# Moving the write-back of the projection weights to the sync engine's queue, with padded weight rows, state copies on VectorE and a two-part last norm

## The chip, the cores and the metric

The kernel runs on the 8 cores of one Trainium2 chip. Each core runs the same program on its own share of the data, with no exchange between cores. The metric is the device time of the slowest core in microseconds, as the median of several executions; the profile is one more execution, recorded by the hardware profiler, and it is shown for its slowest core (core 3). Engines are named PE (TensorE), DVE (VectorE), ACT (ScalarE), POOL (GpSimd) and SP (the sync engine, which only issues DMAs here).

## The reference

One inference step of one layer, on a prompt batch of 4 x 4096 frames and a batch of 32 x 64 frames of running streams, with model width 1024:

```
h = rms_norm(x);  gB, gC, xA, xL, gL = split(h @ w_in)     # w_in: 1024 x 2560
outA = gB * causal_conv3(gC * xA)
c    = causal_conv4(xL) + b
r, i = sigmoid(block_diag(c, wa) + ba), sigmoid(block_diag(c, wx) + bx)
a    = exp(-8 r softplus(a_param))
h_t  = a_t h_{t-1} + sqrt(1 - a_t^2) (i_t c_t)             # sequential in time
outB = h * gelu(gL)
x = x + concat(outA, outB) @ w_out
x = x + relu(rms_norm(x) @ w_up)^2 @ w_down                # 1024 x 4096 x 1024
y = rms_norm(x)
```

Besides y, the last inputs of both convolutions and the last recurrent state are outputs. All inputs are fp32 in DRAM.

## The kernel before

**Work of a core.** A core computes 2048 prompt frames (half of one stream) as four tiles of 512 frames, M0 to M3, and 256 frames of running streams as one tile S. Because the second half of a stream needs the recurrent state of the first, every core also runs four lean tiles L0 to L3 over the first half, only through the recurrence. The order of the recurrence is L0, L1, S, L2, L3, M0, M1, M2, M3.

**Weights.** The weights lie in DRAM as `wall`, 84 chunks of 128 x 1024 fp32: chunks 0 to 19 are the input projection, 20 to 51 the up matrix and 52 to 83 the down matrix. POOL issues casting DMAs (line 103, which is the line of every DMA). The 20 projection chunks are cast straight into SBUF, four into upper slots of `ring` and sixteen into `uT` (which later holds the activations of the wide matrices); L tiles, S and M0 use them there. The other 64 chunks are cast from DRAM to DRAM, into the bf16 scratch `wscr`. Later each matmul group that needs a chunk has it loaded from `wscr` into a ring slot by SP (`PER`); the ring has 4 slots at first, 8 after M0's projection, and 8 more in `uS` once S is done. M1 to M3 need the projection chunks too, so `g_back` writes the 20 chunks from SBUF to `wscr`: it waits in the plan until all 20 projections of M0 are placed, and ACT issues the 20 DMAs, with up to 20 under way.

**Order.** Each engine has one in-order list of instructions. The lists are made when the kernel is built, by a list scheduler (`Weaver`): strands of work are generators with a priority, and the scheduler always places the instruction that could start first by its own model of durations, DMA landing times (`_emit`) and buffers. A waiting DMA or instruction holds all that is behind it in its list. For casts the model allows six under way (`PACE`) and counts 5.8 us per unit `mb`.

**State copies.** In `g_mb`, one pass of mixer B for one of four channel groups c: the three last inputs of the convolution are copied from `halx` into `xb` before the projection is evicted; after the convolution the new last three go back to `halx`; the recurrence is a scan on DVE (line 815) and its last column goes to `h0_p`, the initial value of the next tile's scan. These three copies run on POOL, the engine that issues the casts. `g_ma` is one pass of mixer A.

**The wide matrices.** `g_mlp` runs the 32 up chunks (line 963; `g_relu` squares on DVE or POOL) and the down chunks in two column halves (line 987). For M3's second half the four row blocks are finished one after the other (lines 975 and 980), so that only the last block's ending is uncovered. `g_epi` adds a half to x; after the second half it takes the sum of squares over 1024 columns (ACT), the reciprocal root (ACT, ACT), scales (DVE, `sb_xsl` L506) and stores 512 KB through POOL's queue. Line 495 is the helper of all ACT activations, 498 of tensor-tensor, 502 of tensor-scalar, 506 of scalar-tensor-tensor, 511 of copies. Lines 711 and 715 are the projections from SBUF and from the ring, 916 the output projection, 642 the transposes of a norm.

Of the kernel before, what the change touches and what calls it, by code (L numbers as in the profile page):

```python
# [11 lines left out]
D = 1024  # L12
# [4 lines left out]
GK1 = GK0 * 0.044715  # L17
PAR_COLS = 156

class Buf:  # L20
# [169 lines left out]
class Weaver:  # L190
# [110 lines left out]
    def _emit(self, s, st):  # L301
        r = s.req
        if r[0] == "op":
            _, eng, dur, fns, rd_, wr_, ring = r
            if ring is not None:
                slot_b, scr, issue, land = self._ring_times(ring)
                self.t["sp"], self.t["hw"] = issue, land
                slot_b.tw = land
                ap, buf = ring["load"]()
                fns = fns(ap)  # L310
                rd_ = list(rd_) + [buf]
            self.S.group(eng, fns, rd_, wr_)
            end = st + dur
            self.t[eng] = end - self.OVER.get(eng, 0.0)
            for b in rd_:
                b.tr = max(b.tr, end)
            for b in wr_:
                b.tw = end
        else:
            _, q, out, in_, rd_, wr_, pool, mb, kw = r  # L320
            self.S.dma(q, out, in_, rd_, wr_, pool, **kw)
            ch = {"pool": "sw", "sp": "hw", "act": "hx"}[q]
            self.t[q] = st + (0.7 if q == "pool" else 0.06)
            at = max(self.t[q] + 2.0, self.t[ch])
            land = at + (mb * 5.8 if pool == "cv" else mb * 3.6 * self._share(ch, at) + 3.0)
            self.t[ch] = land - (0.0 if pool == "cv" else 3.0)
            self.landed.setdefault(pool, []).append(land)
            for b in rd_:
                b.tr = max(b.tr, land)
            for b in wr_:  # L330
                b.tw = land
# [18 lines left out]
def build_program():  # L350
# [9 lines left out]
    flag_d = din("flag", [128, 2])  # L360
    wall = din("wall", [NCHUNK, 128, 1024])
    wout_d = din("wout", [128, 8 * 1024])
# [7 lines left out]
    with ExitStack() as es:  # L370
        S = Sched(nc, es)
        for name, n in (("ring", 16), ("x", 8), ("cv", 24), ("wb", 20), ("par", 6), ("st", 8), ("sto", 2)):
            S.dma_pool(name, n)
# [154 lines left out]
        def g_back(oc):  # L528
            ap, bufs = first[oc]
            yield tok("projM0", 20)  # L530
            yield DMA("act", wscr[oc], ap, bufs, [scr_b[oc]], "wb", 0.26)

        def g_conv(order):
            for chunk in order:
                if chunk < CH_UP:
                    ap, bufs = first[chunk]
                    yield DMA("pool", ap, wall[chunk], [], bufs, "cv", 0.52)
                    W.spawn(g_back(chunk), 400)
                else:
                    yield DMA("pool", wscr[chunk], wall[chunk], [], [scr_b[chunk]], "cv", 0.52)  # L540
                if chunk == 15:
# [42 lines left out]
        def mk_tile(name, kind, src, row0, N, Sq, prio, ydst=None, yrow0=0, fix=None, last=False):  # L584
# [3 lines left out]
            t.lean = kind == "L"  # L588
            t.xs, t.h1, t.h2 = {}, None, None
            t.hw = 256 if kind == "S" else 512  # L590
            return t
# [141 lines left out]
        def g_gl(t, c, T, N):  # L733
            (b,) = yield get(P_bank)
            yield proj(t, 16 + c, b, N)
            W.mark("proj" + t.name)
            yield CP("act", 0.54 * (N + 200) / 712, T["gl"][:, 0:N], bank_ap(b, N), [bank_b[b]], [T["b_gl"]])
            W.put(P_bank, [b])
# [6 lines left out]
        def g_mb(t, c, q):  # L745
# [4 lines left out]
            if Sq == 1:  # L750
                yield CP("pool", 0.4, T["xb"][:, 0:3], halx[:, 3 * c:3 * c + 3], [halx_b[c]], [xbb])
            else:
                yield CP("pool", 0.4, xb3[:, :, 0:3], stT3[:, c, 8:20].rearrange("p (s k) -> p s k", k=3), [par_b], [xbb])
            (b,) = yield get(P_bank)
            yield proj(t, 12 + c, b, N)
            W.mark("proj" + t.name)
            if t.lean:
                yield tok("rs" + t.name)
# [13 lines left out]
            if Sq == 1:  # L772
                yield CP("pool", 0.4, halx[:, 3 * c:3 * c + 3], T["xb"][:, L:L + 3], [xbb], [halx_b[c]])
                if t.fix == "mask":
# [37 lines left out]
            if Sq == 1:  # L812
                if t.kind == "M" or t is not Ls[0]:
                    yield tok(("h0", c), chain_pos[t.name])
                yield OP("dve", 1.35, lambda e: e.tensor_tensor_scan(out=h, data0=a, data1=i_, initial=h0_p[:, c:c + 1], op0=ALU.mult,
                                                                     op1=ALU.add), [T["b_a"], T["b_i"], h0_b[c]], [T["b_xc"]])
                yield CP("pool", 0.36, h0_p[:, c:c + 1], h[:, L - 1:L], [T["b_xc"]], [h0_b[c]])
                if t.fix == "mask":
# [21 lines left out]
        def g_ma(t, c, q):  # L840
# [11 lines left out]
            yield proj(t, 8 + c, bX, N)  # L852
            W.mark("proj" + t.name)
            tA, ya = A["tA"][:, 0:N], A["ya"][:, 0:N]
            yield CP("act", 0.54 * f, tA, bank_ap(bX, N), [bank_b[bX]], [A["b_tA"]])
            W.put(P_bank, [bX])
            (bC,) = yield get(P_bank)
            yield proj(t, 4 + c, bC, N)
            W.mark("proj" + t.name)
            yield TT("dve", 0.6 * f, pb3[:, :, 2:2 + L], v3(bank_ap(bC, N), Sq), v3(tA, Sq), ALU.mult, [bank_b[bC], A["b_tA"]], [pbb])  # L860
            W.put(P_bank, [bC])
# [3 lines left out]
            yield proj(t, c, bB, N)  # L865
            W.mark("proj" + t.name)
            for k in (1, 2):
                yield STT(0.8 * f, ya3, pb3[:, :, k:k + L], caw[:, 4 * k + c:4 * k + c + 1], ya3, ALU.mult, ALU.add,
# [129 lines left out]
        def g_epi(t, j, b, half):  # L998
# [4 lines left out]
            W.put(P_bank, [b])  # L1003
            W.mark(("ep", t.name, j))
            if half == 0:
                return
# [95 lines left out]
```

How the kernel before makes its waits and increments, by code:

```python
            def f(e):  # L139
                for waits, fns, inc in self.prog[name]:
                    for k, v in waits:
                        e.wait_ge(self.sem[k], v)
                    ins = None
                    for fn in fns:
                        ins = fn(e)
                    if inc is not None:
                        ins.then_inc(self.sem[inc[0]], inc[1])
```

## Time and profile before

| | |
|---|---|
| Median of 3 runs | 976.19 us (975.68 to 979.18) |
| Profiled execution, its own time | 975.16 us |
| Its span, first to last instruction, core 3 | 973.6 us |
| Spans of the eight cores | 954.0 to 973.6 us |
| PE busy | 836.7 us, 86% of the span |
| DVE, ACT, POOL busy | 485.2, 447.4, 206.4 us |
| DMA moved | 159.71 MB; HBM read 168.38 MB, written 31.52 MB |

Times within the profile are microseconds from the start of the span. In a timeline row, the bracket at the end gives the idle time of the engine just before the row and what released it. A "share" of a DMA queue is the time that its packets took, as a share of 16 DMA engines over the window. Queue q0 carries the DMAs that POOL issues, q1 those of SP and q10 those of ACT. PEclk is TensorE's granted clock as a fraction of 2.4 GHz, mixed over the stretch from its two levels of 1.2 and 2.4 GHz.

### The profile page before, as it was taken

What the parts mean: (1) busy time and instruction counts of PE and PEld (TensorE: products, weight loads), DVE (VectorE), ACT (ScalarE), POOL (GpSimd) and SP (SyncE); (2) the same over time, 40 slices, a digit from 0 to 9 for tenths busy, and PEclk for the clock granted to TensorE, in tenths of its full rate; (3) what the DMA queues carried; (4) which work ended last, traced back from release to release, by engine and by line L of the source; (5) the groups of instructions that cost most, each with busy time, mean ns of one, the idle gap of its engine ahead of it and who ended that gap; (6) DMA issues with size and microseconds to landing.
All of it is one profiled execution on the core that took longest, in us unless ns stands there. A gap on an engine that the chain in (4) does not pass through costs nothing.

```text
span 973.6 us, 14675 instructions; the slowest of 8 cores (954.0 to 973.6 us)
## 1 busy us (share of the span) xinstructions
PE 836.7 (86%) x4136; PEld 399.5 (41%) x4136; DVE 485.2 (50%) x741; ACT 447.4 (46%) x808; POOL 206.4 (21%) x379
## 2 busy tenths in 40 slices
PE   4666685679733999999999999999989999999994
PEld 1223433444311444444444444444444444444441
DVE  3697865579822669531214477540456646131021
ACT  3788765858813367422104586210548602043011
POOL 3122233545310014201003313000322200032000
PEclk9898887979976999999999999999999999999997
DMA  9999788899999555428847744334865415575521
GB/s 227 231 195 172 109 140 165 174 172 156 149 158 283 154 140 152 141 76 239 280 143 234 230 143 146 112 97 152 256 190 146 124 51 179 153 240 152 153 80 65
DMA packets 70815, 159.71 MB, mean 164 GB/s; under 512 B 9040, under 2 KB 9168, under 8 KB 68688
## 3 DMA queue, kind: packets, MB, share of 16 engines
q1 hardware_dynamic: 55008, 99.70, 34.9%
q0 software_dynamic: 8240, 33.82, 21.2%
q10 hardware_dynamic: 7488, 25.25, 9.0%
q8 instruction: 35, 0.57, 0.2%
q14 instruction: 44, 0.36, 0.1%
HBM read 168.38 MB, written 31.52 MB: 205 GB/s over the span
## 4 chain that ended last, share of the span: by engine, by line
PE 65%; DMA 12%; issue 7%; DVE 6%; ACT 6%; ACTq 3%; POOL 0%; DVEq 0%; POOLq 0%; SPq 0%
PE ps L963 19%; PE ps L987 19%; PE ps L715 9%; PE ps L916 6%; DMA sb_ring<-wscr 6%; PE ps L711 4%; ACT sb_t_rig L495 3%; DMA sb_xsl<-xp 3%; ACTq L103 3%; PE ps L980 2%; DVE sb_t_xc L506 1%; DMA sb_xsl<-xl 1%; PE ps L642 1%; PE ps L665 1%; PE ps L786 1%
## 5 line engine op out<-in xcount | busy, mean ns | idle before, releaser
L963 PE MATMUL ps<-sb_hT,sb_ring 128*128 128x512 bf16 (+1 forms) x896 | 179.9, 357 | 21.7 <-DMA sb_ring<-wscr 21.2
L495 ACT ACTIVATE sb_junk<-sb_xsl 128x1024 bf16<-128x1024 f32 x54 | 56.9, 1054 | 255.8 <-DVE sb_xsl L498 245.7
L498 POOL TENSOR_TENSOR sb_uT<-sb_rl 128x512 bf16<-128x512 bf16 x64 | 74.0, 1156 | 387.0 <-ACT sb_stat L495 195.1
L495 ACT ACTIVATE sb_rl<-ps 128x512 bf16<-128x512 f32 (+1 forms) x160 | 88.2, 552 | 126.2 <-PE ps L963 124.9
L498 DVE TENSOR_TENSOR sb_xsl<-ps,sb_xsl 128x512 f32<-128x512 f32 (+1 forms) x55 | 44.9, 852 | 188.9 <-PE ps L987 119.9
L963 PEld LDWEIGHTS ps<-sb_hT,sb_ring 128*128 128x128 bf16 x896 | 89.1, 100 | 106.6 <-issue 25.0
L987 PE MATMUL ps<-sb_uS,sb_uT 128*128 128x512 bf16 x472 | 104.8, 379 | 2.0 <-DVE sb_xsl L498 1.9
L987 PE MATMUL ps<-sb_ring,sb_uT 128*128 128x512 bf16 x424 | 94.1, 379 | 0.0
L963 PE MATMUL ps<-sb_hT,sb_uS 128*128 128x512 bf16 x384 | 85.8, 379 | 0.0
L506 DVE SCALAR_TENSOR_TENSOR sb_t_xc<-sb_t_xb,sb_par,sb_t_xc 128x512 f32<-128x512 f32 (+1 forms) x108 | 78.5, 740 | 12.8 <-ACT sb_t_xc L495 11.9
L495 ACT ACTIVATE sb_t_rig<-sb_t_rig 128x512 f32<-128x512 f32 (+2 forms) x92 | 62.0, 686 | 37.7 <-issue 23.0
L498 DVE TENSOR_TENSOR sb_uT<-sb_rl 128x512 bf16<-128x512 bf16 x64 | 27.3, 427 | 95.2 <-ACT sb_rl L495 86.2
L495 ACT ACTIVATE sb_t_rig<-sb_t_rig,sb_cst 128x1536 f32<-128x1536 f32 (+3 forms) x72 | 71.5, 1004 | 2.5 <-DVE sb_t_rig L502 0.9
L715 PE MATMUL ps<-sb_hT,sb_ring 128*128 128x512 bf16 x312 | 72.2, 379 | 0.1
L987 PEld LDWEIGHTS ps<-sb_uS,sb_uT 128*128 128x128 bf16 x472 | 45.9, 98 | 57.5 <-issue 3.0
L916 PE MATMUL ps<-sb_wout,sb_mix 128*128 128x512 bf16 x288 | 65.5, 388 | 0.0
L987 PEld LDWEIGHTS ps<-sb_ring,sb_uT 128*128 128x128 bf16 x424 | 41.3, 98 | 48.8 <-issue 0.2
L642 PE MATMUL ps<-sb_identb,sb_hb 128*128 128x128 bf16 x288 | 21.5, 221 | 39.3 <-ACT sb_t_rig L495 31.4
L963 PEld LDWEIGHTS ps<-sb_hT,sb_uS 128*128 128x128 bf16 x384 | 37.3, 98 | 43.6
L665 PE MATMUL ps<-sb_xsl,sb_gfb 128*128 128x512 f32 x64 | 37.7, 728 | 20.3 <-ACT sb_xsl L495 20.3
L495 ACT ACTIVATE sb_t_rig<-ps,sb_der 128x512 f32<-128x512 f32 (+1 forms) x72 | 47.1, 661 | 16.8 <-PE ps L786 16.4
L711 PE MATMUL ps<-sb_hT,sb_uT 128*128 128x256 bf16 (+2 forms) x320 | 50.0, 298 | 5.2 <-DVE sb_hT L498 2.4
(97 smaller groups left out, 1041.0 us busy)
## 6 DMA issues: line engine op xcount, KB each, us to landing
sb_ring<-wscr SPq DMA_DIRECT2D x244, 256.0 KB, 2.9
sb_uS<-wscr SPq DMA_DIRECT2D x136, 256.0 KB, 2.8
wscr<-wall POOLq DMA_DIRECT2D x64, 256.0 KB, 8.2
sb_xsl<-xp ACTq DMA_DIRECT2D x19, 512.0 KB, 8.6
sb_xsl<-xl ACTq DMA_DIRECT2D x8, 1024.0 KB, 12.6
yp<-sb_xsl POOLq DMA_DIRECT2D x16, 512.0 KB, 5.9
sb_uT<-wall POOLq DMA_DIRECT2D x16, 256.0 KB, 30.8
wscr<-sb_uT ACTq DMA_DIRECT2D x16, 256.0 KB, 18.9
```

Source lines behind the costliest of these rows:

```text
L103: self.prog[q].append((waits, [lambda e: e.dma_start(out=out, in_=in_, **kw)], (k, 16)))
L495: return OP("act", dur, lambda e: e.activation(out=out, in_=in_, func=func, **kw), rd_, wr_)
L498: return OP(eng, dur, lambda e: e.tensor_tensor(out=out, in0=in0, in1=in1, op=op), rd_, wr_)
L506: return OP("dve", dur, lambda e: e.scalar_tensor_tensor(out=out, in0=in0, scalar=scalar, in1=in1, op0=op0, op1=op1), rd_, wr_)
L642: yield PE(0.55, [lambda e, kc=kc: e.transpose(out=pb[:, kc * 128:(kc + 1) * 128], in_=hb_ap[:, kc * 128:(kc + 1) * 128], identity=identb[ ...
L665: yield PE(2 * 1.2, [lambda e, i=i, hf=hf, u=u, ks=ks, b=b: e.matmul(out=bank_ap(b), lhsT=onesf, rhs=xap(ks[i])[:, hf * 512:(hf + 1) * 512 ...
L711: lambda e, kc=kc: e.matmul(out=bank_ap(b, N), lhsT=ap[:, kc * 128:(kc + 1) * 128], rhs=h_ap(t, False, kc, col0, N), start=(kc == 0), stop ...
L715: lambda e, kc=kc: e.matmul(out=bank_ap(b, N), lhsT=slot[:, kc * 128:(kc + 1) * 128], rhs=h_ap(t, False, kc, col0, N), start=(kc == 0), st ...
L916: yield PE(4 * 0.217, [lambda e, kc=kc, half=half, b=b, j=j: e.matmul(out=bank_ap(b), lhsT=mix[:, kc * 512 + j * 128:kc * 512 + (j + 1) * ...
L963: lambda e, kc=kc: e.matmul(out=bank_ap(b, N), lhsT=slot[:, kc * 128:(kc + 1) * 128], rhs=h_ap(t, True, kc, 0, N), start=(kc == 0), stop=( ...
L980: yield PE(32 * 0.217, [lambda e, kc=kc, j=j, bs=bs: e.matmul(out=bank_ap(bs[j]), lhsT=u_ap(t, kc, j * 128, 128), rhs=held[kc // 2][:, (kc ...
L987: lambda e, i=i, j=j: e.matmul(out=bank_ap(bs[j]), lhsT=u_ap(t, 2 * kp + i, j * 128, 128), rhs=slot[:, i * 512:(i + 1) * 512], start=(kp = ...
```

## The change

Four edits. (1) Each write-back of a projection chunk is placed as soon as M0's projection with that chunk is placed, and SP issues it instead of ACT, with at most 8 under way instead of 20. (2) The rows of `wall` are padded from 1024 to 1040 fp32 values in DRAM; casts read 1024 of them; the scheduler counts 5.0 instead of 5.8 for a cast. (3) Three state copies per mixer-B pass of the L and M tiles run on DVE instead of POOL. (4) For tile M3 the final norm takes its sum of squares per column half: the first half's right after that half is added, the second at the end; the scaling and the store are done in two halves of 512 columns, the stores issued by SP.

```diff
+WPAD = 1040
-            land = at + (mb * 5.8 if pool == "cv" else mb * 3.6 * self._share(ch, at) + 3.0)
+            land = at + (mb * 5.0 if pool == "cv" else mb * 3.6 * self._share(ch, at) + 3.0)
-    wall = din("wall", [NCHUNK, 128, 1024])
+    wall = din("wall", [NCHUNK, 128, WPAD])
-        for name, n in (("ring", 16), ("x", 8), ("cv", 24), ("wb", 20), ("par", 6), ("st", 8), ("sto", 2)):
+        for name, n in (("ring", 16), ("x", 8), ("cv", 24), ("wb", 8), ("par", 6), ("st", 8), ("stx", 8), ("sto", 2)):
         def g_back(oc):
             ap, bufs = first[oc]
-            yield tok("projM0", 20)
-            yield DMA("act", wscr[oc], ap, bufs, [scr_b[oc]], "wb", 0.26)
+            yield tok(("used", oc))
+            yield DMA("sp", wscr[oc], ap, bufs, [scr_b[oc]], "wb", 0.26)
-                    yield DMA("pool", ap, wall[chunk], [], bufs, "cv", 0.52)
+                    yield DMA("pool", ap, wall[chunk, :, 0:1024], [], bufs, "cv", 0.52)
-                    yield DMA("pool", wscr[chunk], wall[chunk], [], [scr_b[chunk]], "cv", 0.52)
+                    yield DMA("pool", wscr[chunk], wall[chunk, :, 0:1024], [], [scr_b[chunk]], "cv", 0.52)
 # after each of the 20 projections of M0 (g_gl, g_mb, g_ma), with its own chunk number
+            if t is Ms[0]:
+                W.mark(("used", 16 + c))
 # g_mb
-                yield CP("pool", 0.4, T["xb"][:, 0:3], halx[:, 3 * c:3 * c + 3], [halx_b[c]], [xbb])
+                yield CP("dve", 0.15, T["xb"][:, 0:3], halx[:, 3 * c:3 * c + 3], [halx_b[c]], [xbb])
-                yield CP("pool", 0.4, halx[:, 3 * c:3 * c + 3], T["xb"][:, L:L + 3], [xbb], [halx_b[c]])
+                yield CP("dve", 0.15, halx[:, 3 * c:3 * c + 3], T["xb"][:, L:L + 3], [xbb], [halx_b[c]])
-                yield CP("pool", 0.36, h0_p[:, c:c + 1], h[:, L - 1:L], [T["b_xc"]], [h0_b[c]])
+                yield CP("dve", 0.15, h0_p[:, c:c + 1], h[:, L - 1:L], [T["b_xc"]], [h0_b[c]])
 # g_epi, after a half has been added to x
+            if t is Ms[3]:
+                if half == 0:
+                    (t.st[j],) = yield get(P_stat)
+                ks = t.st[j]
+                ...
+                if half == 0:
+                    yield ACT(0.9, junk[:, 0:512], xh, AF.Square, [x_buf], [sbf, junk_b], accum_out=c1)
+                    yield TS("dve", 0.2, c0, c1, 1.0 / D, EPS, ALU.mult, ALU.add, [sbf], [sbf])
+                    return
+                yield ACT(0.9, junk[:, 0:512], xh, AF.Square, [x_buf], [sbf, junk_b], accum_out=c1)
+                yield ACT(0.3, c1, c1, AF.Ln, [sbf], [sbf], scale=1.0 / D, bias=c0)
+                yield ACT(0.21, c2, c1, AF.Exp, [sbf], [sbf], scale=-0.5)
+                for hf in (0, 1):
+                    xf = x_ap[:, hf * 512:(hf + 1) * 512]
+                    ob = Buf("yo")
+                    yield STT(0.75, xf, xf, c2, gfb[:, hf * 512:(hf + 1) * 512], ALU.mult, ALU.mult, [x_buf, sbf, gfb_b], [ob])
+                    yield DMA("sp", t.ydst[...], xf, [ob], [], "stx", 0.26)
+                return
```

## Rows read from the trace of the kernel before

**Rows 1.** The page: PE busy, and PE and DMA in 40 slices.

```profile
PE 836.7 (86%) x4136; PEld 399.5 (41%) x4136; DVE 485.2 (50%) x741; ACT 447.4 (46%) x808; POOL 206.4 (21%) x379
...
PE   4666685679733999999999999999989999999994
...
DMA  9999788899999555428847744334865415575521
```

**Rows 2.** Stretches of the span, busy time of each engine in each.

```profile
core 3: us, PE busy (x) PEld busy (x) DVE busy (x) ACT busy (x) POOL busy (x), PEclk, DMA share, GB/s
50.00:137.00 87.00, 61.87 (x273) 32.39 (x274) 69.58 (x147) 70.50 (x122) 23.41 (x68) 0.84 0.90 156
137.00:276.00 139.00, 105.92 (x667) 60.35 (x665) 99.81 (x153) 96.27 (x178) 56.54 (x107) 0.90 0.93 158
276.00:307.00 31.00, 0.00 (x0) 0.03 (x1) 6.80 (x11) 7.37 (x11) 3.12 (x6) 0.58 1.03 259
307.00:325.00 18.00, 18.00 (x90) 8.65 (x91) 9.57 (x11) 4.94 (x12) 2.18 (x8) 0.88 0.53 119
...
486.00:959.00 473.00, 468.07 (x2260) 215.04 (x2258) 193.96 (x264) 171.90 (x324) 79.77 (x115) 1.00 0.51 155
```

**Rows 3.** Timeline, 262 to 312 us: start, duration, engine, idle before.

```profile
275.87 22.58 ACTq L103 DMA_DIRECT2D wscr<-sb_uT  x16
...
298.56 0.63 ACT L495 ACTIVATE sb_t_rig<-sb_t_rig 128x512 f32<-128x512 f32 x1 [23.04 <-issue]
...
307.00 1.01 PE L642 MATMUL ps<-sb_identb,sb_hb 128*128 128x128 bf16 x8 [31.38 <-ACT sb_t_rig L495]
```

**Rows 4.** Chain that ended last: the longest of the sixteen issues from 275.87 us.

```profile
281.36 5.72 ACTq L103
```

**Rows 5.** Waits of PE, 137 to 276 us: total, times, longest.

```profile
PE ps L963 <- DMA sb_ring<-wscr: 21.2, 8, 8.2
PE ps L987 <- DMA sb_ring<-wscr: 5.2, 1, 5.2
```

**Rows 6.** DMA queues and issues, 137 to 276 us.

```profile
q0 software_dynamic: 1283, 10.39, 60.1%
q1 hardware_dynamic: 5904, 10.54, 27.6%
...
sb_ring<-wscr SPq DMA_DIRECT2D x40, 256.0 KB, 6.9
wscr<-wall POOLq DMA_DIRECT2D x38, 256.0 KB, 8.2
```

**Rows 7.** DMA queue q0, 28 to 44 us: packets, MB, share.

```profile
q0 software_dynamic: 905, 1.65, 66.6%
```

**Rows 8.** DMA queue q10, 276 to 281 us and 298 to 307 us.

```profile
q10 hardware_dynamic: 679, 1.32, 106.3%
...
q10 hardware_dynamic: 1199, 2.19, 67.3%
```

**Rows 9.** Forms on POOL: busy and mean ns, idle before them.

```profile
L511 POOL COPY sb_h_p<-sb_t_xc 128x1 f32<-128x1 f32 x32 | 13.6, 425 | 123.1 <-DVE sb_t_xc L815 123.1
L511 POOL COPY sb_halx<-sb_t_xb 128x3 f32<-128x3 f32 x32 | 11.6, 365 | 36.5 <-DVE sb_t_xb L498 24.5 <-DVE sb_t_xb L511 11.9
```

**Rows 10.** Forms on DVE: busy and mean ns, idle before them.

```profile
L506 DVE SCALAR_TENSOR_TENSOR sb_t_rig<-sb_t_rig 128x512 f32<-128x512 f32 x32 | 22.6, 706 | 33.4 <-ACT sb_t_rig L495 28.9 <-ACT sb_stat L495 4.4
...
L502 DVE TENSOR_SCALAR sb_h_p<-sb_h_p,sb_flagt 128x1 f32<-128x1 f32 x4 | 0.8, 206 | 0.3 <-POOL sb_h_p L511 0.3
```

**Rows 11.** Timeline, 955 to 974 us, after the last matmul.

```profile
959.40 0.69 DVE L498 TENSOR_TENSOR sb_xsl<-ps,sb_xsl 128x512 f32<-128x512 f32 x1 [2.90 <-PE ps L980]
960.19 1.06 ACT L495 ACTIVATE sb_junk<-sb_xsl 128x1024 bf16<-128x1024 f32 x1 [5.08 <-DVE sb_xsl L498]
...
962.12 1.28 DVE L506 SCALAR_TENSOR_TENSOR sb_xsl<-sb_xsl,sb_stat,sb_gfb 128x1024 f32<-128x1024 f32 x1 [2.02 <-ACT sb_stat L495]
964.02 0.53 POOL L103 DMA_DIRECT2D yp<-sb_xsl  x1 [6.08 <-DVE sb_xsl L506]
```

More of the change, by code:

```diff
@@ L589, in mk_tile @@
             t.xs, t.h1, t.h2 = {}, None, None
+            t.st = {}
             t.hw = 256 if kind == "S" else 512
@@ L756, in g_mb @@
             W.mark("proj" + t.name)
+            if t is Ms[0]:
+                W.mark(("used", 12 + c))
             if t.lean:
@@ L853, in g_ma @@
             W.mark("proj" + t.name)
+            if t is Ms[0]:
+                W.mark(("used", 8 + c))
             tA, ya = A["tA"][:, 0:N], A["ya"][:, 0:N]
@@ L859, in g_ma @@
             W.mark("proj" + t.name)
+            if t is Ms[0]:
+                W.mark(("used", 4 + c))
             yield TT("dve", 0.6 * f, pb3[:, :, 2:2 + L], v3(bank_ap(bC, N), Sq), v3(tA, Sq), ALU.mult, [bank_b[bC], A["b_tA"]], [pbb])
@@ L866, in g_ma @@
             W.mark("proj" + t.name)
+            if t is Ms[0]:
+                W.mark(("used", c))
             for k in (1, 2):
@@ L1004, in g_epi @@
             W.mark(("ep", t.name, j))
+            if t is Ms[3]:
+                if half == 0:
+                    (t.st[j],) = yield get(P_stat)
+                ks = t.st[j]
+                sbf = stat_b[ks]
+                c0, c1, c2 = (stat[:, 3 * ks + q:3 * ks + q + 1] for q in range(3))
+                if half == 0:
[9 more added lines that the diff above has]
+                    yield STT(0.75, xf, xf, c2, gfb[:, hf * 512:(hf + 1) * 512], ALU.mult, ALU.mult, [x_buf, sbf, gfb_b], [ob])
+                    yield DMA("sp", t.ydst[t.yrow0 + j * 128:t.yrow0 + (j + 1) * 128, hf * 512:(hf + 1) * 512], xf, [ob], [], "stx", 0.26)
+                    out_events.append(S.last_dma)
+                return
             if half == 0:
@@ L1065 @@
     shared = {
-        "wall": f(wall), "wout": f(f(w_out[0]).reshape(8, 128, 1024).transpose(1, 0, 2).reshape(128, 8192)),
+        "wall": f(np.pad(wall, ((0, 0), (0, 0), (0, WPAD - 1024)))), "wout": f(f(w_out[0]).reshape(8, 128, 1024).transpose(1, 0, 2).reshape(128, 8192)),
         "wbd": f(wbd.reshape(8, 128, 128).transpose(1, 0, 2).reshape(128, 1024)), "gf": f(norm_f_g),
```

## Prediction

> **What bounds the kernel now.** I read the page first, then the span cut into stretches, then within each stretch what PE waits for. The page gives PE 86% of the span, and its 40 slices show two halves of a different kind: nines from about a third of the span on, fours to eights before it, with DMA at eight to nine tenths there [rows 1]. The stretches make that exact. From 486 to 959 us PE is busy 468.07 of 473 us at the full clock with the DMA engines half used [rows 2]: nothing but less PE work helps there. Before 325 us there are three different stretches.
>
> From 276 to 307 us PE does nothing at all [rows 2]. The timeline shows why: at 275.87 us ACT starts to issue sixteen write-backs one behind the other, which takes it 22.58 us. Only at 298.56 us does it take up the activation that M0's recurrence needs, and PE, whose list has that result's consumers in front, starts again at 307.00 after 31.38 us of idle time [rows 3]. An issue costs 0.4 to 0.9 us while the queue takes it; one of these held ACT for 5.72 us [rows 4]. So the stall is neither ACT's compute nor a data dependence on the write-backs: it is an in-order engine standing at a DMA queue that doesn't accept more. Meanwhile the DMA engines are completely used (share 1.03) [rows 2].
>
> From 137 to 276 us PE is busy 105.92 of 139 us with the DMA engines at 0.93 [rows 2]. 26.4 us of the 33 idle ones are waits for a chunk that SP loads from the scratch [rows 5]. In that stretch the casts take 60.1% of the DMA engines, the ring loads 27.6% for as many bytes, and a ring load of 256 KB takes 6.9 us to land [rows 6]. This stretch is bound by the DMA engines as much as by PE.
>
> From 50 to 137 us DVE and ACT are busy 69.58 and 70.50 of 87 us [rows 2]: the recurrent chains bound it.
>
> **The change, part by part.** The sum starts from the profiled execution, 975.2 us, which is its 973.6 us of span and 1.6 around it; the median of the runs is 976.2, so 1.0 is added at the end.
>
> *Write-backs.* They leave ACT's list, and with them the whole stall: −31.4 us [rows 3]. A part of it could remain only if another wait stands behind it. ACT's activations of that chain need eight or nine microseconds (298.56 to 307), and they were there in any case: without the issues they would have run from 275.9, at the same time as PE's waiting work on the ring. I take them as covered, because PE has S's down chunks to do; if they aren't, 8.4 of the 31.4 us stay. PE's clock was 0.58 in the idle stretch and 0.88 on average in the 18 us after it [rows 2]; those 18.0 us of matmuls would take 15.8 at the full clock: −2.2 us. A clock already full gives nothing; the bound is 0.
>
> The DMA work doesn't vanish. 20 write-backs are 20 x 128 = 2560 packets of 2 KB. In two windows that are nearly all write-backs, 679 packets took all engines for 5 us (5 x 16 / 679 = 0.118 us each) and 1199 took 67.3% of 9 us (0.081 us each) [rows 8]: 2560 x 0.081 to 0.118 / 16 = 13 to 19 us of all engines, 16 taken. It now falls mostly into the stretch from 200 us on.
>
> *Padded rows.* A cast from DRAM to DRAM is now made of few, large packets: 1283 in the stretch for 38 casts are 34 each, so 8 KB written (16 KB read), and 60.1% x 139 x 16 / 1283 = 1.04 us per packet, or 2.2 us of all engines per chunk [rows 6]. With a gap behind each row it can't be taken as one run: I expect 128 packets of 2 KB written. The casts into SBUF have just that form: 905 packets in 16 us at 66.6% are 0.188 us each [rows 7], so 128 x 0.188 / 16 = 1.5 us per chunk. The trace has no DRAM-to-DRAM cast with such rows, so the bounds are 2.2 (no gain per byte) and 1.5. For 38 casts between 137 and 276 us that is 0 to 27 us of DMA time.
>
> DMA work of that stretch: 0.93 x 139 = 129 us now. With the write-backs and no gain by padding it is 129 + 16 = 145, 6 us more than the stretch has: +6. With the full gain it is 129 − 27 + 16 = 118, so the stretch could be up to 20 us shorter, as PE's 106 us allow: −20. Smaller packets should also give the ring loads a better share: now, where both queues have work, each packet of 2 KB that SP fetches stands beside cast packets ten times as long (0.10 against 1.04 us; 27.6% x 139 x 16 / 5904 = 0.104) [rows 6], and PE's waits are all for these loads [rows 5]. But DVE and ACT are busy 100 and 96 us there [rows 2], and the lists are fixed. I take −7, the middle of the bounds.
>
> The Trainium skill (DMA: Bandwidth & Descriptors, "Queues, rings and completion order") says that each DMA engine goes round its queues packet by packet. By it a queue's share goes with packet size, so the padding moves DMA time from casts to ring loads even if a byte costs the same; the trace agrees so far as q1 gets 27.6% against 60.1% for equal bytes [rows 6]. The same page ("How a descriptor splits into AXI transactions") speaks against the change: 4160-byte rows don't start at multiples of 256 bytes, and each row takes 17 transactions for 16. No trace here shows it; as an estimate from that page, 17/16 of 1.5 us is 0.1 us more per cast, which would take about 4 us off the 27.
>
> *Copies on DVE.* 3 x 32 copies leave POOL, where they take 425 and 365 ns and stand in front of casts for 123.1 and 36.5 us of waiting [rows 9]. On DVE the nearest row is an operation on one column per partition, 206 ns [rows 10]: 96 x 0.2 = 19 us of DVE in all. After 325 us it is hidden under PE. Before 276 us it is some 60 copies, 12 us, on an engine busy 80% of its time from 50 to 137 us and 72% after [rows 2]. Bounds 0 and +12; I take +2, since a DVE copy behind a DVE scan also drops a hop to POOL and back, and casts get issued without waiting behind copies. POOL's waits cost PE nothing now (the waits of that stretch are for ring loads), so I book no gain.
>
> *Last norm.* After the last matmul the row now goes 959.40 add, 960.19 square over 1024 columns (1.06 us), two small activations, 962.12 scaling (1.28), 964.02 the store [rows 11]. A square over 512 columns costs about 0.63, as the activation of that shape [rows 3]: −0.43. Scaling in two parts is 2 x 0.71 [rows 10], +0.14 until both are done. SP issues within some 0.1 us of its release where POOL took 0.6 (963.4 to 964.02), and half the bytes are under way earlier: −0.5 and −0.4. Sum −1.2 us, bounds −2 and 0. From the end of POOL's issue (964.55 us) to the end of the span at 973.6 are 9 us of landing and closing, of which I change nothing more.
>
> **Sum.** 975.2 − 31.4 − 2.2 − 7 + 2 − 1.2 = 935.4; with the 1.0 to the median 936.4, so 936 us.
>
> **The rivals.**
>
> *Main: the stall goes, the rest roughly balances:* 936, own range 924 to 951. Chance 0.62.
>
> *A. The DMA engines take much of it back.* The Trainium skill's same page ("Issuing engines are not separate DMA queues") says that the issuing engine saves only issue time. As a mechanism of this kernel: the 31 us stall ran at DMA share 1.03 [rows 2], so that work was done under it: 31 us of DMA work must be placed elsewhere, and from 137 to 276 us only 10 us are free. If padding gives nothing and PE must wait until it is done, 21 to 27 us come back: 936 + 7 + 21 = 964 (955 to 972). Against it: after 325 us half of the DMA time is free, and S's down chunks can go there. Chance 0.16.
>
> *B. More is gained.* Padding gives its 27 us, ring loads land in time and most of the 26.4 us of waits go: −20 for −7, copies free: 921 (912 to 924). For it: those waits are all for ring loads. Against: the chains of DVE and ACT at 70%. Chance 0.14.
>
> *C. Slower: SP's list becomes what ACT's was.* A write-back stands in front of ring loads on SP and in its queue, and must find one of 8 places. If each holds the next load on which PE waits for its own transfer at the share that SP's queue gets (0.8 us of all engines / 0.276 = 2.9 us) and another wait for a place, 20 x 3.5 = 70 us are exposed: 975.2 − 34.8 + 2 + 70 = 1012. It decides from about 1.8 us per write-back (35 / 20). Against: they are spread over M0's projection, PE has SBUF-fed projections between, and four ring slots are ahead. Chance 0.05.
>
> *D. No change by over 0.5%:* half of C's delay. Chance 0.03.
>
> **How the numbers follow.** The range takes the main case, most of B and the near part of A: 917 to 958. Measurement can tell about 0.5%, 4.9 us, from nothing. Faster (below 971.3): main, A nearly whole and B, 0.92; same 0.03; slower 0.05.
>
> **What would show it.** Right: no issues of write-backs on ACT; no PE idle time over about 8 us after 250 us; the output projection of M0 (line 916) starting 30 to 40 us earlier; ring loads landing in 4 to 6 us in the cast stretch; casts with about 128 packets each, 1.5 to 2.2 us of all engines; DVE up by 15 to 20 us in all; the store issued about 1 us sooner after the last matmul. Wrong: PE waits for ring loads above 40 us before 300 us (A or C), SP standing at write-backs, or a DMA queue q0 whose busy time rises with the padding.

## The result, and the profile after

The changed kernel takes 967.88 us (median of 5 runs, 967.54 to 969.38), the kernel before 975.68 in the same comparison: a ratio of 0.9922, 95% interval 0.9898 to 0.9945. That is 7.8 us faster; 936 were forecast, with a range of 917 to 958. In some executions of every kernel the cores of one die run several per cent slower at a lower clock; the ratios leave these out. Lines in the changed file are one higher for helpers (496 ACT activations, 499, 507, 512) and up to 12 higher further down (713 and 717 projections, 928 output projection, 975 up, 999 and 992 down). The slowest core of its profile is core 2.

The page of the changed kernel, rows that answer to [rows 1]:

```profile
span 966.3 us, 14620 instructions; the slowest of 8 cores (962.6 to 966.3 us)
...
PE 850.0 (88%) x4136; PEld 403.4 (42%) x4136; DVE 490.9 (51%) x846; ACT 449.8 (47%) x816; POOL 170.3 (18%) x279
...
PE   4676785676957999999999999999999999999997
...
DMA  8999999999996455427946855515784425575542
```

PE is busy longer than before, 850.0 against 836.7 us, for the same matmuls. The gap of 31 us, which made the threes of the twelfth and thirteenth slice before, is gone. But PE's slices from the seventh to the thirteenth stand at five to seven, with a single nine, and DMA stands at nine tenths up to the twelfth. The same stretches as in [rows 2]:

```profile
137.00:276.00 139.00, 94.30 (x520) 51.41 (x518) 84.30 (x164) 80.53 (x146) 40.19 (x70) 0.77 1.02 171
276.00:307.00 31.00, 23.26 (x116) 11.20 (x116) 19.05 (x34) 24.35 (x41) 4.82 (x11) 0.94 0.84 183
307.00:325.00 18.00, 16.81 (x92) 7.97 (x91) 11.26 (x14) 8.02 (x19) 0.00 (x0) 1.00 0.32 103
```

The hole from 276 to 307 us is filled, 23.26 us of PE work in place of 0. But from 137 to 276 us PE does 94.30 us instead of 105.92 [rows 2], at a clock of 0.77 instead of 0.90 and with the DMA engines at 1.02 instead of 0.93. The two effects cancel, which a cut at 309 us shows best, where M0's output projection starts in both kernels (309.5 us before, 309.3 now). First the kernel before, then the changed one; the columns are those of [rows 2]:

```profile
0.00:309.00 309.00, 196.04 (x1035) 105.16 (x1036) 203.58 (x362) 201.30 (x352) 96.52 (x221) 0.85 0.94 180
309.00:959.00 650.00, 640.36 (x3102) 294.33 (x3100) 279.60 (x378) 244.49 (x452) 109.38 (x157) 1.00 0.53 159
```

```profile
0.00:309.00 309.00, 209.15 (x1023) 108.44 (x1024) 200.63 (x417) 200.73 (x348) 79.31 (x166) 0.83 0.98 178
309.00:960.00 651.00, 640.71 (x3115) 295.00 (x3112) 288.13 (x427) 247.83 (x465) 91.03 (x113) 1.00 0.55 160
```

At 309 us both kernels have the same PE work ahead of them, 640.36 and 640.71 us. They have also moved the same amount of data, 180 and 178 GB/s over 309 us, or 55.6 and 55.0 MB, and the DMA engines were busier with it (0.94 and 0.98 of the time). What PE stood idle in one piece before, it now loses in two ways. The 31 us of stall are gone, but its idle time up to 309 us fell by 13 us only (from 113.0 to 99.9), since other waits grew by 18; and its work took 13 us longer (209.15 for 196.04), with the granted clock of the stretch from 137 us at 0.77 instead of 0.90. The chain that ended last in the changed kernel runs through three ring loads for 64 of the 79 us from 208.7 to 287.7; start, duration, what:

```profile
208.73 20.13 DMA sb_ring<-wscr
...
230.93 14.01 DMA sb_ring<-wscr
...
257.66 30.08 DMA sb_ring<-wscr
```

PE's waits for them from 137 to 309 us (total, times, longest), to be held against [rows 5], which has 26.4 us in 9 waits:

```profile
PE ps L975 <- DMA sb_ring<-wscr: 37.5, 20, 5.8
```

And the DMA queues of the changed kernel from 137 to 276 us, against [rows 6]:

```profile
q0 software_dynamic: 5641, 10.27, 63.8%
q1 hardware_dynamic: 7111, 12.75, 35.4%
...
wscr<-wall POOLq DMA_DIRECT2D x35, 256.0 KB, 20.9
sb_ring<-wscr SPq DMA_DIRECT2D x33, 256.0 KB, 13.4
wscr<-sb_uT SPq DMA_DIRECT2D x14, 256.0 KB, 18.7
```

A ring load lands after 13.4 us instead of 6.9, a cast after 20.9 instead of 8.2. The casts now have 128 packets of 2 KB each, but they are not cheaper. Per byte, the POOL queue took 60.1% x 139 us / 10.39 MB = 8.0 us of all engines for a MB before [rows 6], and takes 63.8% x 139 us / 10.27 MB = 8.6 us now. A chunk is 0.262 MB, so that is 2.1 us per chunk before and 2.3 now, where 1.5 was hoped for.

So where do 7.8 us come from? The timeline of the changed kernel after the last matmul:

```profile
956.51 3.62 PE L992 MATMUL ps<-sb_uS,sb_uT 128*128 128x512 bf16 x16
960.23 0.69 DVE L499 TENSOR_TENSOR sb_xsl<-ps,sb_xsl 128x512 f32<-128x512 f32 x1 [3.20 <-PE ps L992]
961.02 0.63 ACT L496 ACTIVATE sb_junk<-sb_xsl 128x512 bf16<-128x512 f32 x1 [5.50 <-DVE sb_xsl L499]
...
962.52 1.41 DVE L507 SCALAR_TENSOR_TENSOR sb_xsl<-sb_xsl,sb_stat,sb_gfb 128x512 f32<-128x512 f32 x2 [1.60 <-ACT sb_stat L496]
```

The last matmul ends at 956.51 + 3.62 = 960.1 us and the span at 966.3: 6.2 us. Before it was 959.3 to 973.6, 14.3 us [rows 11]. PE ends 0.8 us later than before, and all of the gain, and a little more, lies behind PE's last instruction. It is so on all eight cores: 14.3 us on each before, 6.2 to 6.4 us now.

### The profile page after: what moved, and what is told of

It reads as the page before. It is cut to its first block, busy times and chain, and to the rows that moved or that the text cites. A ratio compares the mean times of both kernels' runs of the same rounds, so it can differ in the third digit from the quotient of the medians.

```text
span 966.3 us, 14620 instructions; the slowest of 8 cores (962.6 to 966.3 us)
## 1 busy us (share of the span) xinstructions
PE 850.0 (88%) x4136; PEld 403.4 (42%) x4136; DVE 490.9 (51%) x846; ACT 449.8 (47%) x816; POOL 170.3 (18%) x279
## 4 chain that ended last, share of the span: by engine, by line
PE 62%; DMA 19%; ACT 8%; issue 6%; DVE 4%; ACTq 0%; DVEq 0%; POOL 0%; SPq 0%; POOLq 0%
PE ps L999 19%; PE ps L975 18%; DMA sb_ring<-wscr 11%; PE ps L717 9%; PE ps L928 6%; ACT sb_t_rig L496 5%; DMA sb_xsl<-xp 3%; PE ps L713 3%; PE ps L992 2%; PE ps L667 2%; DMA sb_xsl<-xl 1%; PE ps L644 1%; DMA sb_xsl<-xs 1%; DMA yp<-sb_xsl 1%; PE ps L792 1%
## 5 line engine op out<-in xcount | busy, mean ns | idle before, releaser
L975 PE MATMUL ps<-sb_hT,sb_ring 128*128 128x512 bf16 (+1 forms) x880 | 184.8, 367 | 44.2 <-DMA sb_ring<-wscr 37.5
L496 ACT ACTIVATE sb_junk<-sb_xsl 128x1024 bf16<-128x1024 f32 (+1 forms) x58 | 57.6, 994 | 249.1 <-DVE sb_xsl L499 238.1
L975 PE MATMUL ps<-sb_hT,sb_uS 128*128 128x512 bf16 x400 | 89.4, 379 | 0.0
L507 DVE SCALAR_TENSOR_TENSOR sb_t_xc<-sb_t_xb,sb_par,sb_t_xc 128x512 f32<-128x512 f32 (+1 forms) x108 | 77.2, 733 | 14.2 <-ACT sb_t_xc L496 13.1
L717 PE MATMUL ps<-sb_hT,sb_ring 128*128 128x512 bf16 x336 | 77.7, 379 | 0.0
L496 ACT ACTIVATE sb_t_rig<-sb_t_rig,sb_cst 128x1536 f32<-128x1536 f32 (+4 forms) x72 | 71.7, 1007 | 3.5 <-DVE sb_halx L512 0.8
L496 ACT ACTIVATE sb_t_rig<-sb_t_rig 128x512 f32<-128x512 f32 (+2 forms) x92 | 61.9, 685 | 14.3 <-DVE sb_t_rig L507 11.9
L713 PE MATMUL ps<-sb_hT,sb_uT 128*128 128x256 bf16 (+2 forms) x320 | 52.6, 310 | 9.0 <-DVE sb_t_xb L499 3.1
L713 PE MATMUL ps<-sb_hT,sb_ring 128*128 128x512 bf16 (+1 forms) x192 | 49.3, 410 | 4.0 <-ACT sb_t_rig L496 4.0
## 6 DMA issues: line engine op xcount, KB each, us to landing
sb_xsl<-xl ACTq DMA_DIRECT2D x8, 1024.0 KB, 12.8
```

The source lines that it names most:

```text
L496: return OP("act", dur, lambda e: e.activation(out=out, in_=in_, func=func, **kw), rd_, wr_)
L507: return OP("dve", dur, lambda e: e.scalar_tensor_tensor(out=out, in0=in0, scalar=scalar, in1=in1, op0=op0, op1=op1), rd_, wr_)
L713: lambda e, kc=kc: e.matmul(out=bank_ap(b, N), lhsT=ap[:, kc * 128:(kc + 1) * 128], rhs=h_ap(t, False, kc, col0, N), start=(kc == 0), stop ...
L717: lambda e, kc=kc: e.matmul(out=bank_ap(b, N), lhsT=slot[:, kc * 128:(kc + 1) * 128], rhs=h_ap(t, False, kc, col0, N), start=(kc == 0), st ...
L975: lambda e, kc=kc: e.matmul(out=bank_ap(b, N), lhsT=slot[:, kc * 128:(kc + 1) * 128], rhs=h_ap(t, True, kc, 0, N), start=(kc == 0), stop=( ...
```

## The experiments

All ratios are to the kernel before, run on the same chip beside each kernel, with 95% intervals. Absolute times are compared only where the kernel before measured the same: its median was 975.2 to 976.0 us beside all kernels but wb_tail_hold, after_wb_act and hold_ups20, where it was 981.7. Except where the text says so, the scheduler lays out all instruction lists anew for each kernel, so that a small edit also moves other instructions.

### The end of the kernel

**only_tail**: only the fourth edit (`g_epi` for M3) on the kernel before.

> Kernel before with the two-part last norm and its stores by SP alone. Theory 1 (closing): after the last matmul the changed kernel needs 6.2 us to the end of the span where the one before needs 14.3, and most of that is not the shorter norm but what follows the last store when POOL issues it; so this edit alone gives 7 to 8.5 us and the three others together give nothing. Theory 2 (the sum on record): it gives 1.2 us (0 to 2), and 6 us or more of the measured gain come from the 31 us stall that is gone.

Measured: 0.9923 (0.9896 to 0.995), as much as the whole change. The profiled span:

```profile
span 965.4 us, 14715 instructions; the slowest of 8 cores (949.3 to 965.4 us)
```

**tail_whole_sp**: the norm whole as before, only the queue of M3's stores changed.

```diff
-            yield DMA("pool", t.ydst[...], x_ap, [x_buf], [], "st", 0.52)
+            yield DMA("sp" if t is Ms[3] else "pool", t.ydst[...], x_ap, [x_buf], [], "stx" if t is Ms[3] else "st", 0.52)
```

> Kernel before with M3's four last stores issued by SP, the norm whole as before. Theory 1 (closing belongs to the queue that issues the last store): 6 to 7 us faster than before, with the span ending 7 to 8 us after the last matmul. Theory 2 (the gain is the split norm): under 1 us.

Measured: 0.994 (0.9909 to 0.9972), 5.9 us. Its span is 972.0 us; the last matmul and the scaling:

```profile
961.23 3.62 PE L980 MATMUL ps<-sb_uS,sb_uT 128*128 128x512 bf16 x16
...
967.67 1.28 DVE L506 SCALAR_TENSOR_TENSOR sb_xsl<-sb_xsl,sb_stat,sb_gfb 128x1024 f32<-128x1024 f32 x1 [2.02 <-ACT sb_stat L495]
```

That is 7.1 us from the end of the last matmul (964.85) to the end of the span, with the same norm.

**tail_split_pool**: the two-part norm, its half stores issued by POOL.

```diff
-                    yield DMA("sp", t.ydst[...], xf, [ob], [], "stx", 0.26)
+                    yield DMA("pool", t.ydst[...], xf, [ob], [], "stx", 0.26)
```

> Kernel before with the two-part norm, its two half stores issued by POOL. Theory 1: at most 1 us faster than before, since the last store still goes through POOL's queue; the issue of two instead of one costs POOL 0.5 us. Theory 2 (split norm): as much as the changed kernel's tail, 7 to 8 us.

Measured: 1.0018 (0.9991 to 1.0045). Its span is 974.0 us:

```profile
956.13 3.62 PE L981 MATMUL ps<-sb_uS,sb_uT 128*128 128x512 bf16 x15
...
962.14 1.42 DVE L506 SCALAR_TENSOR_TENSOR sb_xsl<-sb_xsl,sb_stat,sb_gfb 128x512 f32<-128x512 f32 x2 [1.60 <-ACT sb_stat L495]
963.45 1.21 POOL L103 DMA_DIRECT2D yp<-sb_xsl  x2 [5.70 <-DVE sb_xsl L506]
```

From the last matmul (959.75) to the end of the span are 14.2 us: the shorter norm alone brings nothing. The DMA column shows when the last bytes move. The kernel before, in pieces of 2 us:

```profile
964.00:966.00 2.00, 0.00 (x0) 0.00 (x0) 0.00 (x0) 0.00 (x0) 0.53 (x1) 0.50 0.46 188
966.00:968.00 2.00, 0.00 (x0) 0.00 (x0) 0.00 (x0) 0.00 (x0) 0.00 (x0) 0.50 0.18 74
968.00:970.00 2.00, 0.00 (x0) 0.00 (x0) 0.00 (x0) 0.00 (x0) 0.00 (x0) 0.50 0.00 0
```

and only_tail, whose span ends at 965.4:

```profile
964.00:966.00 2.00, 0.00 (x0) 0.00 (x0) 0.00 (x0) 0.00 (x0) 0.00 (x0) 0.50 0.31 116
```

Before, the last bytes move before 968 us and the span goes on to 973.6, for more than 5.6 us with no DMA. With SP as the last issuer the span ends within the stretch in which the last bytes move. What fills that time is an instruction that the kernel's code doesn't name: the closing DRAIN on POOL, behind the last instruction of its list. The kernel before, tail_split_pool and tail_whole_sp (duration in ns, then its start):

```profile
L149 POOLq DRAIN  x1: 9357/9357/9357, 964.0 to 964.0; - x1
...
L149 POOLq DRAIN  x1: 9692/9692/9692, 964.1 to 964.1; - x1
...
L149 POOLq DRAIN  x1: 9557/9557/9557, 910.6 to 910.6; - x1
```

It takes 9.4 to 9.7 us in all three. Where POOL issues the last store it starts at 964.0 us, with that store, and ends at 973.4, 0.2 us before the span. Where SP issues M3's stores, POOL's list is at its end at 910.6 us, and its DRAIN is over long before PE is done; SP's own DRAIN takes 7 ns. So what the queue of the last stores is worth is 6 us, and its cause is in the trace; splitting the norm is worth about 1 us beside it (0.9923 against 0.994, intervals that overlap). What POOL does in its DRAIN no run shows.

### Padding and copies alone

**before_padded**: `WPAD = 1040` and the sliced reads on the kernel before, the scheduler's 5.8 kept, so that all lists are as before.

> Kernel before with wall's rows padded to 1040 in DRAM, all instruction lists as before. Theory 1 (padding gives nothing per byte: the 137 to 276 us stretch of the changed kernel has 10.27 MB of casts in 63.8% of the engines, the one before 10.39 MB in 60.1%): casts of about 128 packets take 1.9 to 2.1 us of all engines each, the time is within 5 us of before. Theory 2 (the sum on record): casts at 1.5 us each, the stall at 276 us starts up to 20 us earlier, 7 to 20 us faster.

Measured: 1.0012 (0.9982 to 1.0042). DMA queues, 137 to 276 us:

```profile
q0 software_dynamic: 5796, 10.54, 64.2%
q1 hardware_dynamic: 5904, 10.54, 30.4%
```

That is 64.2% x 139 us / 10.54 MB = 8.5 us of all engines for a MB, or 2.2 us per chunk, against 8.0 and 2.1 before [rows 6]. The whole run says the same. Queue q0 of the kernel before and of before_padded, whole span:

```profile
q0 software_dynamic: 8240, 33.82, 21.2%
...
q0 software_dynamic: 15408, 33.82, 22.4%
```

The same bytes take 22.4% x 979.6 = 219 us of all engines instead of 21.2% x 973.6 = 206, some 6% more. The packets are 7168 more, or 112 for each of the 64 casts from DRAM to DRAM: a cast has 128 packets of 2 KB where it had 16 of 16 KB. (The counts of these lines also hold 16 packets of 4 bytes for every DMA.) Beside a cast into SBUF, which took 66.6% x 16 us / 1.65 MB = 6.5 us for a MB [rows 7], the padded one costs 31% more for the same number of bytes in the same packets. So the padding made nothing cheaper. Ring loads took 30.4% for the same 10.54 MB as before in 27.6%: they didn't gain by it either.

**after_wpad1024**: `WPAD = 1024` in the changed kernel, lists as there.

> Changed kernel with the rows of wall not padded, all instruction lists as in the changed one. Theory 1 (padding gives nothing): within 4 us of the changed kernel's 967.9, casts again of about 34 packets. Rival (small cast packets give the ring loads a fairer share when write-backs run as well): 8 us or more slower than the changed kernel, with longer landings of ring loads.

Measured: 0.9977 (0.9947 to 1.0007) against 0.9922 of the changed kernel. That is some 5 us slower, more than theory 1's 4 and less than the rival's 8. The rows' padding may be worth some 5 us where write-backs run too; the intervals all but touch, and I don't count it as settled. The rival's reason isn't borne out: without the padding a ring load lands after 12.6 us from 137 to 276 us, with it after 13.4.

**only_copies**: the three `CP("pool", ...)` of `g_mb` as `CP("dve", ...)`, nothing else in the code. (What this kernel computes for the prompts in mixer B is wrong, and why stays open; it is used for its time and trace alone.)

> Kernel before with the three state copies on VectorE, nothing else. Theory 1 (DMA-bound): within 5 us of before, the stall of some 31 us still there. Theory 3 (the copies eat the gain): 15 us or more slower. Sum on record: 0 to 12 us slower, 2 taken.

Measured: 0.9983 (0.996 to 1.0006). In the changed kernel the copies cost DVE 17 us in all, where 19 were booked; the row of one column is 147 ns, the others 192 and 202:

```profile
L512 DVE COPY sb_halx<-sb_t_xb 128x3 f32<-128x3 f32 x32 | 6.1, 192 | 0.0
L512 DVE COPY sb_t_xb<-sb_halx 128x3 f32<-128x3 f32 x32 | 5.8, 202 | 0.2
L512 DVE COPY sb_h_p<-sb_t_xc 128x1 f32<-128x1 f32 x32 | 4.7, 147 | 0.9
```

In only_copies ACT again stands 28.4 us at its sixteen write-backs, but what PE waits for in that time is a ring load, 21.1 us in one piece (PE's waits from 137 us on):

```profile
PE ps L987 <- DMA sb_ring<-wscr: 21.1, 1, 21.1
PE ps L963 <- DMA sb_ring<-wscr: 15.3, 5, 9.6
```

So even where ACT stands still, a ring load can be the last thing PE waits for.

### The write-backs and the DMA engines

**only_wb**: only the first edit on the kernel before.

> Kernel before with the write-backs placed one by one and issued by SP, nothing else. Theory 1 (the DMA engines bound everything up to the end of M0's mixer, rival A): ACT's stall is gone, but ring loads land in 12 us or more instead of 6.9 while write-backs run and PE's waits for them grow by about what was gained: within 8 us of before. Theory 2 (the sum on record): 25 to 35 us faster. Theory 3 (the three state copies on VectorE, not the DMA engines, ate the gain in the changed kernel): 20 us or more faster here.

Measured: 1.0015 (0.9993 to 1.0037). ACT's stall is gone, and with it nothing else. PE's waits from 137 to 309 us:

```profile
PE ps L973 <- DMA sb_ring<-wscr: 31.9, 11, 8.0
PE ps L997 <- DMA sb_ring<-wscr: 17.5, 5, 7.1
```

49.4 us against 26.4 [rows 5]: 23 us of waiting for ring loads have come for 31 us of stall, and M0's output projection starts at 313.0 us where it started at 309.5. The DMA engines stand at 0.94 from 0 to 309 us, as before. Theory 3 (the copies eat the gain) falls with this run and the one above.

**after_wb_act**: `DMA("act", wscr[oc], ...)` in the changed kernel, placed as there.

> Changed kernel with the write-backs placed one by one as there, but issued by ScalarE. Theory 1 (what matters is DMA work; an engine stands at the queue only when many are issued in a row): within 4 us of the changed kernel's 967.9. Rival (the queue that issues is what matters; any write-back on ScalarE holds up activations, or SP's own queue delays ring loads behind write-backs): over 8 us from it, slower or faster.

Measured: 0.9886 (0.9851 to 0.9921), against 0.9922 (0.9898 to 0.9945): which queue issues them makes no difference that was measured, once they aren't in a row. A ring load lands after 12.8 us here too, though no write-back stands in SP's queue.

**before_no_wb**: the kernel before without write-backs.

```diff
         def PER(dur, mk, rd_, wr_, chunk):
+            chunk = chunk if chunk >= CH_UP else chunk + CH_UP
...
-                    W.spawn(g_back(chunk), 400)
```

> Kernel before without its 20 write-backs, hence without ACT's stall (M1 to M3 load the first 20 chunks of the up matrix in place of the projection chunks; only the write-backs are left out). Theory 1 (the DMA engines bound everything up to the end of M0's mixer, so that the stall only covered DMA work that had to be done anyway): as much as leaving them out of the changed kernel gave, 12 us, plus or minus 5: 959 to 969 us. Theory 2 (the stall costs its 31 us by itself): 940 to 946 us.

Measured: 0.9775 (0.9757 to 0.9793), 21.5 us: between the two theories, so both were off. M0's output projection starts 16 us earlier than before (309.5 to 293.2), not 31:

```profile
293.18 4.54 PE L916 MATMUL ps<-sb_wout,sb_mix 128*128 128x512 bf16 x12
```

**after_no_wb**: the same edit in the changed kernel.

> Changed kernel without its 20 write-backs: M1 to M3 load the first 20 chunks of the up matrix in place of the projection chunks, so the same number of ring loads is made and only the write-backs are left out. Theory 1 (DMA-bound): 5.2 MB less to move in the bound part, 13 to 30 us faster than the changed kernel, so 938 to 955 us. Theory 3 (copies or the placement of the list are what costs): under 8 us faster than the changed kernel.

Measured: 0.9794 (0.9762 to 0.9826), 11.8 us less than the changed kernel, a little below the 13 to 30 of theory 1.

**fewer_casts**:

```diff
         def PER(dur, mk, rd_, wr_, chunk):
+            chunk = chunk if chunk < CH_DOWN else chunk - 32
...
-        order = [12, ...] + list(range(CH_UP, NCHUNK))
+        order = [12, ...] + list(range(CH_UP, CH_DOWN))
```

> Changed kernel without the casts of the 32 chunks of the down matrix; loads of a down chunk read the up chunk of the same number instead, so that ring loads, write-backs and all arithmetic stay in number and size. 32 x 2 us of all DMA engines are left out. Theory 1 (DMA-bound): 25 to 45 us faster than the changed kernel (923 to 943 us), PE's waits for ring loads small. If the chains of VectorE, ScalarE and PE bind instead: under 15 us.

Measured: 0.951 (0.9486 to 0.9535), 926.6 us, 41 us less than the changed kernel for 32 casts left out, or 1.3 us each where one takes 2.3 us of all engines. M0's output projection starts at 278.7 us. Queues from 137 to 276 us:

```profile
q0 software_dynamic: 1747, 3.16, 19.5%
q1 hardware_dynamic: 11078, 19.96, 51.5%
...
sb_ring<-wscr SPq DMA_DIRECT2D x56, 256.0 KB, 5.5
```

A ring load lands in 5.5 us and PE's waits for them from 137 to 345 us fall to 10.8 us. Nothing but DMA work was taken away, and over half of it came back as time: this is the most direct sign of the bound. That it is 41 of some 70 us (32 x 2.3) says that DMA work is not the only one.

### The order of the ring loads

If the DMA engines are the bound until M0's mixer is done, and half free afterwards (0.55 from 309 us), then what should wait is the loading that M0's mixer doesn't need.

**hold_ups** (on the changed kernel, `g_mlp`; **hold_ups20** has 20 for 12; **hold_down** has the same line before S's first down half instead):

```diff
             for fc in range(32):
+                if t is Ss and fc == 12:
+                    yield tok("mixM0", 8)
                 (b,) = yield get(P_bank, 1, keep)
```

> Changed kernel with S's up chunks from the 13th on (and so its down chunks) held in the plan until M0's mixer is placed, so that the ring loads they need don't stand in PE's list before M0's projections; they come where the DMA engines are half free. Theory 1 with the order as its lever: M0's output projection starts at 275 to 295 us instead of 309, and the kernel is 8 to 25 us faster than the changed one (943 to 960). Rival (the DMA work is only moved and PE waits for it after 310 us): within 5 us of the changed kernel, with waits for ring loads between 290 and 350 us.

Measured: 0.9839 (0.9817 to 0.9861), 959.7 us, faster than both kernels. M0's output projection starts at 270.6 us, 39 us sooner, and PE's work from 276 to 307 us stands at 29.17 of 31 us:

```profile
137.00:276.00 139.00, 91.98 (x471) 46.45 (x481) 108.04 (x205) 98.60 (x167) 33.14 (x59) 0.82 1.04 159
276.00:307.00 31.00, 29.17 (x209) 18.41 (x210) 18.19 (x22) 14.38 (x37) 7.82 (x12) 1.00 0.71 185
```

Yet only 8 us of the 39 arrive: from 137 to 276 us PE does 91.98 us instead of 94.30, and new waits have come (PE, 137 to 345 us):

```profile
PE ps L792 <- DVE sb_halx L512: 13.0, 7, 3.9
PE ps L977 <- DMA sb_ring<-wscr: 12.5, 6, 4.2
PE ps L644 <- DVE sb_hb L503: 11.8, 3, 8.9
```

> Changed kernel with only S's down chunks held until M0's mixer is placed. In the changed kernel's trace only four groups of down chunks stand before M0's output projection, all after 293 us. Theory 1: within 4 us of the changed kernel, since the ring loads that hold up M0 are those of the up chunks.

Measured: 0.9995 (0.9972 to 1.0018), 7 us slower than the changed kernel; within 4 us was expected, so this is a miss, though M0's output projection starts at 307.5 us, as theory 1 has it. Holding loads that didn't stand in the way gains nothing there; where the 7 us are lost was not looked into.

> Changed kernel with S's up chunks held from the 21st on instead of the 13th. Theory 1: eight more ring loads (8 x 1 us of all engines, and their matmuls) stand before M0's mixer: between the changed kernel and the one held from the 13th, 958 to 968 us, with M0's output projection starting at 275 to 300 us.

Measured: 0.9897 (0.9864 to 0.9931), with the output projection at 297.3 us: the start moves by degrees as expected, but the time is that of the changed kernel.

**wb_tail_hold**: first and fourth edit and the hold at 12, on the kernel before.

> Kernel before with the write-backs on SP, the two-part last norm and S's up chunks from the 13th on held until M0's mixer is placed; rows of wall not padded, state copies on GpSimd. Theory 1 (padding and copies give nothing, only DMA work and its order count): within 4 us of the held changed kernel's 959.7. If padding or copies help once the order is right: 8 us or more slower than that. If they hurt (leaving the write-backs out gave 21.5 us in the kernel before and 11.8 in the changed one): 950 or less.

Measured: 0.9847 (0.9808 to 0.9885), as hold_ups without any of the padding and copies.

### What single edits don't explain

Without write-backs and with the two-part norm the gain should be 0.9775 x 0.9923 = 0.970; the changed kernel without write-backs has 0.9794.

> Kernel before without the 20 write-backs (the loads of projection chunks read up chunks instead), with the two-part last norm and the three state copies on VectorE; rows not padded. If copies and lists without padding cost nothing: 21.5 + 7.3 = 29 us faster than before, ratio 0.970. If the copies (with the lists that the scheduler makes with them) are the 10 us that are missing in the changed kernel without write-backs: ratio about 0.980 as there.

> The same, with the padded rows and the scheduler's 5.0 for a cast in place of the copies on VectorE. If padding and lists cost nothing: ratio 0.970. If they are the missing 10 us: about 0.980.

Measured: 0.9883 (0.9852 to 0.9915) with the copies, 0.9805 (0.9769 to 0.9842) with the padding. Against 0.970, the copies lose 18 us, outside both expectations, and the padding 10; both together lose 9. So neither edit has a fixed price of its own. What the three kernels share is that the scheduler makes other lists. Whether it is the lists was not tried with lists held fixed, and stays open.

## Why the prediction was wrong, point by point

- **"They leave ACT's list, and with them the whole stall: −31.4 us", and "I take −7".** This is the step that failed. The stall did go, but the prediction charged the DMA work only against the stretch from 137 to 276 us (129 + 16 − 27). It left out what its own rival A says: the stall itself ran at a DMA share of 1.03, so 31 us of DMA work were done in it and had to be done somewhere. The four terms of stall, clock, stretch and copies were −38.6 us; measured is the start of M0's output projection at 309.3 instead of 309.5 us, so they sum to 0. only_wb (1.0015), fewer_casts (41 us from 32 casts) and the equal bytes at 309 us show that DMA work took the stall's time back. How much of the 13 us by which PE's work grew is a cost of its own, beside the DMA work, no run separates. Rival A had the mechanism, with 0.16 of the chance. That its 955 to 972 us held the result is partly luck: it let 21 to 27 us come back, where all 38.6 did, and the end of the kernel, which no rival had, made up for it.
- **PE's clock.** The −2.2 us were booked after the stall, and there the clock is 1.00 now (307 to 325 us). But the prediction left the stretch before as it was. With 18 waits for ring loads in it instead of 9, the granted clock stands at 0.77 from 137 to 276 us instead of 0.90, and PE's busy time is up by 13.3 us in all.
- **Padded rows.** The gain of 0 to 27 us was at its lower end or under it: 2.1 us per chunk went to 2.2 (before_padded) and 2.3 (changed kernel), and the sign of being wrong, a queue q0 whose busy time rises, came true (60.1% to 64.2%). The prediction divided q0's packets by its casts and read 34 packets of 8 KB; they are 16 of 16 KB and 16 of 4 bytes. With these the cast into SBUF costs 1.7 us per chunk and not 1.5, so that the lower bound was too low as well. The Trainium skill (DMA: Bandwidth & Descriptors, "How a descriptor splits into AXI transactions") counts one more transaction for a row that doesn't start at a multiple of 256 bytes, 17 for 16; as an estimate from it, a padded cast costs 6% more. The trace agrees in size (8.0 to 8.5 us for a MB), but it doesn't single out that reason: ring loads, whose rows weren't padded, took 10% more as well.
- **Ring loads get a better share.** They don't land sooner, 13.4 us in place of 6.9: the engines are full (1.02). Write-backs in front of them in SP's queue aren't the reason, since they land after 12.8 us with the write-backs on ACT. The Trainium skill (DMA: Bandwidth & Descriptors, "Issuing engines are not separate DMA queues") says that DMAs of all issuing engines run on the same 16 DMA engines, and that issuing from several saves only the time to issue; after_wb_act agrees (0.9886 against 0.9922).
- **Copies on DVE: +2.** Size nearly right in DVE's time (17 us for 19), no effect on the whole that was measured (0.9983).
- **Last norm: −1.2.** The mechanism booked, a shorter norm, was right and small. The second step that failed is "9 us of landing and closing, of which I change nothing more": the change moves the last store from POOL to SP, and tail_whole_sp, tail_split_pool and POOL's DRAIN of 9.4 us show that 6 us of them hung on that. The term measured 7.5 us (only_tail), six times the 1.2 booked, and is the whole measured gain.
- **Rival C** (slower by SP's list): no write-back delayed SP enough; from 137 to 309 us SP's queue waited 3.6 us in all for write-backs to land.

## What to carry to other kernels

In what this case shows, an idle engine is worth its idle time only if the resource behind it is idle too: before booking a stall as a gain, read the DMA share inside it, and count bytes up to the next point where another engine binds. Where the DMA engines bound, gains came from fewer bytes (before_no_wb, fewer_casts) or from moving loads behind that point (hold_ups), not from another queue or issuer. Don't divide a queue's packets by its DMAs without looking at their sizes; divide its time by its bytes. Read the span from the last matmul to its end as a stage of its own, and note which engine issues the last DMA.

## What the hardware showed that was not expected

- POOL closes its list with a DRAIN of 9.4 to 9.7 us. When POOL issues the last store, it runs from there, and the span goes on for more than 5.6 us after the last bytes; with SP as the issuer it is over by then, and the span ends with the bytes. Last matmul to end: 14.3 and 14.2 us with POOL (whole and split norm), 7.1 and 6.2 us with SP.
- A cast from DRAM to DRAM costs as much in 16 packets of 16 KB as in 128 of 2 KB, or a little less: 8.0 us of all DMA engines for a MB against 8.5 (before_padded) and 8.6 (changed kernel). A cast into SBUF in packets of 2 KB took 6.5 us.
